# Attention rounds: a third buffer of probabilities, and another order of the work on ScalarE and VectorE

**Trace summary.** How to read it: one execution, slowest core, us unless ns; L and a number is a source line. 1 busy time by engine, 2 the same in 40 slices (tenths; PEclk the granted TensorE clock), 3 DMA queues, 4 the chain that set the end, 5 groups by cost and what they waited for, 6 DMA issues and landing times. The chain is left out here.

```text
span 1569.2 us, 17367 instructions
## 1 busy us (share of the span) xinstructions
PE 1377.1 (88%) x6214; PEld 1091.4 (70%) x6214; DVE 959.4 (61%) x1262; ACT 615.3 (39%) x929; POOL 171.4 (11%) x150
## 2 busy tenths in 40 slices
PE   7997997888679999999958787888876999999995
PEld 1455786777458888888836676777754888888884
DVE  5786786886965555555567778877537333333344
ACT  2234545663344342534324334233324435243430
POOL 0503220002510000000330000000142000000022
PEclk9998999999879999999978988989997999999998
DMA  8443332105626565565211122121220322223221
GB/s 332 146 173 121 109 113 89 32 23 183 206 70 203 185 198 193 186 205 179 94 54 66 56 93 81 67 68 41 90 71 27 108 94 94 94 94 107 94 80 54
DMA packets 47373, 179.34 MB, mean 114 GB/s; under 512 B 6007, under 2 KB 6263, under 8 KB 43800
## 3 DMA queue, kind: packets, MB, share of 16 engines
q1 hardware_dynamic: 44312, 165.55, 31.3%
q0 software_dynamic: 3008, 13.11, 2.6%
HBM read 165.53 MB, written 10.49 MB: 112 GB/s over the span
## 5 line engine op out<-in xcount | busy, mean ns | idle before, releaser
L1432 PE MATMUL bank<-hhi,whi 128*128 128x512 f32 x864 | 343.6, 398 | 34.8 <-DVE hlo L985 22.4
L1434 PE MATMUL bank<-hhi,wlo 128*128 128x512 f32 x864 | 339.9, 393 | 0.0
L1433 PE MATMUL bank<-hlo,whi 128*128 128x512 f32 x864 | 339.8, 393 | 0.0
L972 DVE TENSOR_TENSOR wlo<-raw,whi 128x1024 fp32r<-128x1024 f32 x180 | 234.8, 1307 | 67.9 <-ACT whi L647 65.4
L1432 PE MATMUL bank<-ghi,whi 128*128 128x512 f32 x576 | 224.9, 390 | 4.6 <-DVE glo L1371 4.6
L1433 PE MATMUL bank<-glo,whi 128*128 128x512 f32 x576 | 224.5, 390 | 0.0
L1434 PE MATMUL bank<-ghi,wlo 128*128 128x512 f32 x576 | 224.5, 390 | 0.0
L1432 PEld LDWEIGHTS bank<-hhi,whi 128*128 128x128 f32 x864 | 164.2, 190 | 81.3 <-issue 30.6
L647 ACT ACTIVATE whi<-raw 128x1024 fp32r<-128x1024 f32 x180 | 188.6, 1050 | 6.4 <-DMA raw<-in_wpack 5.6
L1434 PEld LDWEIGHTS bank<-hhi,wlo 128*128 128x128 f32 x864 | 164.3, 190 | 34.8
L1433 PEld LDWEIGHTS bank<-hlo,whi 128*128 128x128 f32 x864 | 164.6, 190 | 32.6
(11 more groups left out here) (250 smaller groups left out, 2072.6 us busy)
## 6 DMA issues: line engine op xcount, KB each, us to landing
raw<-in_wpack SPq DMA_DIRECT2D x180, 512.0 KB, 3.4
araw<-in_apack SPq DMA_DIRECT2D x40, 512.0 KB, 3.4
amore<-in_apack SPq DMA_DIRECT2D x36, 512.0 KB, 3.3
ablk<-in_ahead SPq DMA_DIRECT2D x8, 1024.0 KB, 8.6
spectra<-scratch SPq DMA_DIRECT2D x8, 1024.0 KB, 4.2
araw<-spectra POOLq DMA_DIRECT2D x8, 1024.0 KB, 5.1
fs<-in_decay SPq DMA_DIRECT2D x8, 256.0 KB, 3.7
scratch<-in_decay SPq DMA_DIRECT2D x8, 256.0 KB, 3.0
```

The source lines that it names most:

```text
L972: TT(wlo[:, s, :], raw[:, r, :], f(whi[:, s, :]), ALU.subtract).then_inc(lo_done, 1)
L1432: mm(o, lh, rh, start=first, stop=False)
L1433: mm(o, lh, rl, start=False, stop=False)
L1434: return mm(o, ll, rh, start=False, stop=last)
```

**Old kernel.**

| what | value |
|---|---|
| median of 3 runs | 1569.68 us |
| the profiled execution's own time | 1570.97 us |
| its span in the trace | 1569.2 us |
| granted TensorE clock, mean of the span | 0.942 of full speed |
| busy share of the span: PE, DVE, ACT | 88%, 61%, 39% |
| attention, 27 us from 283 to 310 us: busy PE, DVE, ACT | 22.02, 22.73, 17.77 us |
| granted clock in that stretch | 1.00 |

**Reference program.**

```python
def gqa_attend(q, k, v):
    s = jnp.einsum('bqkgd,bskd->bkgqs', q, k).astype(jnp.float32) * (q.shape[-1] ** -0.5)
    p = jax.nn.softmax(s, axis=-1).astype(v.dtype)
    return jnp.einsum('bkgqs,bskd->bqkgd', p, v)
...
k_all = jnp.concatenate([k_l, k_c], axis=1)     # 512 latent + 256 context keys
v_all = jnp.concatenate([v_l, v_c], axis=1)
o = lax.map(lambda qblk: gqa_attend(qblk, k_all, v_all), qb)   # blocks of 128 queries
```

**Patch.** The probabilities get a third buffer (and with it row sums and their inverses), so an exponential waits for the transposes of the block three before it. On ACT the exponential of block n-1 now stands ahead of the high part of block n-3 within round n. On DVE the low part of block n-3 leads round n, and the division of block n-2 follows it. PE's order stays; it reads the buffer by the new number.

```diff
-        PROB = [S[:, 2 * n:2 * n + 2, :].rearrange("p a b -> p (a b)")[:, 0:NK] for n in range(2)]
+        PROB = [S[:, 2 * n:2 * n + 2, :].rearrange("p a b -> p (a b)")[:, 0:NK] for n in range(3)]
...
# ACT, round n, after the output's high part
+                m = n - 1
+                if 0 <= m < NQ:
+                    act.wait_ge(nmax_done, m + 1)
+                    if m >= 3:
+                        act.wait_ge(pt_done, m - 2)
+                    if m == 0:
+                        act.wait_ge(rq_done, 1)
+                    own(A(bmax[:, m % 2:m % 2 + 1], nmax[:, m % 2:m % 2 + 1], ACT.Copy, scale=rq[:, m:m + 1]))
+                    A(PROB[m % 3], score(m), ACT.Exp, bias=bmax[:, m % 2:m % 2 + 1], scale=rq[:, m:m + 1],
+                      accum_out=rsum[:, m % 3:m % 3 + 1]).then_inc(exp_done, 1)
                 m = n - 3
                 if 0 <= m < NQ:
                     act.wait_ge(pt_done, m + 1)
...
                       turned(m).rearrange("p (b c) -> p b c", b=KT), ACT.Copy).then_inc(phi_done, 1)
-                m = n - 1
-                if 0 <= m < NQ:
-                    act.wait_ge(nmax_done, m + 1)
-                    if m >= 2:
-                        act.wait_ge(pt_done, m - 1)
...
# DVE, round n
-                m = n - 2
-                if 0 <= m < NQ:
-                    dve.wait_ge(exp_done, m + 1)
-                    if m >= 2:
-                        dve.wait_ge(p_done, m - 1)
-                    own(nc.vector.reciprocal(rinv[:, m % 2:m % 2 + 1], rsum[:, m % 2:m % 2 + 1]))
-                    TS(PROB[m % 2], PROB[m % 2], rinv[:, m % 2:m % 2 + 1], None, ALU.mult).then_inc(p_done, 1)
                 m = n - 3
                 if 0 <= m < NQ:
                     dve.wait_ge(phi_done, m + 1)
                     at = slice((m % 2) * P, (m % 2 + 1) * P)
                     TT(plo[:, m // 2 % 2, :, at], turned(m).rearrange("p (b c) -> p b c", b=KT),
                        f(phi[:, m // 2 % 2, :, at]), ALU.subtract).then_inc(plo_done, 1)
+                m = n - 2
+                if 0 <= m < NQ:
+                    dve.wait_ge(exp_done, m + 1)
+                    if m >= 3:
+                        dve.wait_ge(p_done, m - 2)
+                    own(nc.vector.reciprocal(rinv[:, m % 3:m % 3 + 1], rsum[:, m % 3:m % 3 + 1]))
+                    TS(PROB[m % 3], PROB[m % 3], rinv[:, m % 3:m % 3 + 1], None, ALU.mult).then_inc(p_done, 1)
                 if n < NQ:
                     dve.wait_ge(score_done, n + 1)
```

More of the change, by code:

```diff
@@ L118, in build @@
         nmax = sb("nmax", [P, 2])
-        rsum = sb("rsum", [P, 2])
-        rinv = sb("rinv", [P, 2])
+        rsum = sb("rsum", [P, 3])
+        rinv = sb("rinv", [P, 3])
         asum = sb("asum", [P, ADA_QUARTER])
@@ L1589, in _ @@
                         ins = nc.tensor.transpose(turned(m)[:, kt * P:(kt + 1) * P],
-                                                  PROB[m % 2][:, kt * P:(kt + 1) * P], ident)
+                                                  PROB[m % 3][:, kt * P:(kt + 1) * P], ident)
                     ins.then_inc(pt_done, 1)
```

**Effect.** Change in run time: +2.7%.

The changed kernel takes 1608.42 us (median of four runs, 1606.56 to 1618.88), the kernel before 1568.33 us beside it. The medians differ by 40.1 us: slower. The ratio, from the means of six executions of the changed kernel (two more took 1609.18 and 1613.97 us), is 1.0273 with a 95% interval of 1.0236 to 1.0311. The profiled execution took 1618.88 us with a span of 1617.1 us.

The account below looks back on a forecast made before the run. ScalarE and VectorE taking turns were to bound the attention: 4.97 us a round, 1.47 us more in each of about 29 rounds, 42.6 us in all. 1569.7 + 42.6 = 1612.3 us, predicted as 1613 us, range 1601 to 1628 us.

Parts of the forecast that it names:

- the two engines take turns: Attention, from round 3 on: no main work of ScalarE and VectorE overlaps; 1.47 us more in each of about 29 rounds.
- one turn costs the sum of its instructions: Attention round: 4.62 us of ScalarE and VectorE instructions plus 0.35 us for reciprocal, row-sum read and hand-overs, 4.97 us.
- PE's work fits into the pauses: Attention rounds: PE's work fits while ScalarE and VectorE alternate; its idle time costs nothing more if the clock stays up.
- if the granted clock stays up: Condition on PE in the attention: its idle time then costs nothing more; no size given for a fall.
- VectorE's other reductions fit: Attention rounds: VectorE's reductions outside the main loop fit into the pauses, with no added time.
- The sum: Whole kernel: 1569.7 us plus 42.6 us for the longer attention rounds, 1612.3 us; later stages only start later.
- The strongest way to a faster kernel: Attention: turns overlap and PE, freed of 19.7 us of waits, sets the pace; about 1552 us; chance of faster 0.03.

**Why the prediction was right, and where a term was off.**

The prediction was 1613 us, in a range of 1601 to 1628; the changed kernel took 1608.42 us against 1568.33 before. The main cause of the 40.1 us is a loop through two engines, which ScalarE's new order closes and VectorE's new order lengthens by the division. ScalarE's exponential of a block needs VectorE's newest maximum; the high part stands behind that exponential; VectorE's round begins with the low part of that high part; and the next maximum stands behind the low part and the division. One round of it takes 4.73 us in the traces, against 3.50 us before. Over the 29 rounds of the full loop that is 137.1 us in place of 101.1, 36.0 us more.

- **That the two engines take turns: right.** With the low part made one round later, and both orders and all instructions kept, the kernel took 1580.66 us: 28 us of the 40 came back. With ScalarE's new order alone, so that the division runs beside ScalarE, a round took 4.00 us and the kernel 1585.79 us; with VectorE's new order alone there was no such loop, and it took 1576.22 us. The forecast had both orders together close the loop; ScalarE's is enough.
- **That one turn costs the sum of its instructions, 4.62 us, plus an estimated 0.35 us: the size was off.** The round is 4.73 us, so the small instructions and hand-overs cost 0.11 us. An instruction of the same engine starts a little before the one ahead of it ends (the maximum starts 0.53 us after a division that takes 0.62), and this pays for most of the reciprocal (0.15 us), the read of the row sum (0.19 us) and the 0.03 us from engine to engine. With 42.6 us forecast and 36.0 measured, the term was 6.6 us too large.
- **That PE's work fits into the pauses: this step failed in some rounds.** The prediction left the time open to a falling clock ("if the granted clock stays up") and gave it no price. The granted clock fell from 1.00 before to 0.75 to 0.87 in the first trace, value products came late, and a copy of the output that waits for them held up ScalarE's exponential. That made nine rounds of 4.9 to 6.4 us, which cost 7.8 us together in the slowest execution, and nine that cost 4.3 us in a second one of 1609.77 us. With this copy moved to the end of ScalarE's round, every round was back at 4.73 us.
- **That VectorE's other reductions fit: right.** VectorE still stood idle before each low part, for 65.5 us in all.
- **The sum: near the mark partly by luck.** From the first high part to the end of the span the trace before has 1316.2 us (253.0 to 1569.2), the two traces of the changed kernel 1362.6 (254.5 to 1617.1) and 1359.1 (248.9 to 1608.0): 46.4 and 42.9 us more. Less their long rounds (7.8 and 4.3 us) both come to 38.6 us, and the kernel with the copy moved, which has none, to 38.2. Of the 38.6 us, 36.0 are the turns, 1.6 the last two rounds and 1.0 the stages behind. The forecast had 42.6 us in one term: too much for the hand-overs, and nothing for the last rounds, the stages behind and the long rounds, errors that nearly cancelled. The 40.1 us of the medians also hold the stages ahead of the attention, which none of these kernels alters: in the eight traces the first high part starts between 248.9 and 254.5 us. That the first trace has a mean round of 4.97 us, the number forecast, is chance: it mixes rounds of 4.73 with long ones.
- **The strongest way to a faster kernel, turns that overlap and PE setting the pace at about 1552 us, did not come about.** (1569.7 less the 19.7 us of waits would be 1550.) With two of three value products left out PE had less to do, and the kernel still took 1608.31 us with rounds of 4.73 us.

What stays open is how many long rounds a typical execution has, as only two executions of the changed kernel and one of the kernel before were traced. The times do not tell: the two kernels whose traces have no long rounds took 1606.76 and 1608.31 us, the changed kernel 1608.42 us, and the start of the attention alone moved by 5.6 us between two executions of the same kernel (first high part at 248.9 and at 254.5 us). No run has the third buffer alone; the kernel with it and VectorE's new order took 1576.22 us, so it is not what costs 40 us.

**What to carry to other kernels.**

When work is reordered on two engines that feed each other, write down each engine's order for one round and follow the waits until you return to where you began: a loop that closes within one round costs the sum of all its steps, each round, however idle the engines look. Moving one step a round later opens such a loop without a new buffer, as 1580.66 us in place of 1608.42 us showed. In such a sum count only from start to start. A step that waits for a third engine is better placed behind the loop's steps on its engine: here this removed the long rounds, worth 4 to 8 us in the traces, though the times by themselves do not show the gain.

**What the runs showed of the hardware.**

The granted clock of TensorE fell where the new orders made PE wait for other engines. These are PE's waits before the transposes (us in total, times, the longest), first in the changed kernel from 256 to 391 us, then before the change from 283 to 310 us:

```profile
PE bank L1589 <- DVE scratch L1203: 36.1, 18, 2.8
```

```profile
PE bank L1589 <- ACT scratch L795: 5.0, 4, 1.3
```

In the changed kernel, with idle times of up to 2.8 us, the clock of 27 us stretches was 0.75 to 0.87, and 0.82 to 0.94 in the second trace; before the change it was 1.00 in the stretch named. With two of three value products left out it was 0.75 to 0.81. The length of the longest wait alone does not order the kernels: with ScalarE's new order alone PE's waits in the full loop were at most 1.4 us and the clock 0.92 to 0.97, and with VectorE's new order alone they were up to 1.6 us at a clock of 1.00 from 283 to 337 us. The fall cost time here only where the copy stood ahead of the exponential: with the copy moved every round took 4.72 to 4.74 us at clocks of 0.84 to 0.94.
